# Shared expert of a mixture-of-experts block: three fp32r products, copies behind the scores, router ahead of gate/up, two stores issued by Pool

## The diff under test

The shared gate/up product of tiles 2 to 7 (not of 0 and 1) and the shared down product of all tiles become three fp32r products each: high by high, high by low, low by high. ScalarE copies the high parts of the tokens behind each tile's scores and those of the weights at the end of the first loop and in turn 1 of the second; VectorE subtracts for the low parts. The parts of the tokens lie where the down weights of the routed experts are loaded and where their low gate/up part is written, and the high part of the shared gate/up weights lies where expert 1's gate/up weights land, so these loads now wait for the last shared gate/up product. The down product and its sum run one turn later. The router's product stands in front of the gate/up product of tiles 0 and 1. The last two stores are issued by GpSimd and have a semaphore of their own.

```diff
@@ SyncE
             sp.wait_ge(s["xo_done"], 2 * NT)
-            for e in range(NGU):
-                load_gu(sp, e, e)
+            load_gu(sp, 0, 0)
+            gu_in(sp, 0, 0)
+            sp.wait_ge(s["sh_done"], NT)
+            load_gu(sp, 1, 1)
             for e in range(NDN):
                 load_dn(sp, e, e)
-            for e in range(NGU):
-                gu_in(sp, e, e)
+            gu_in(sp, 1, 1)
             for e in range(NDN - 1):
                 dn_in(sp, 1, e)
-            for j in range(NT - 2, NT):
-                store_acc(sp, j)
@@ GpSimd
+            for j in range(NT - 2, NT):
+                store_acc(pool, j)
             gather(pool, 4, 0, last_token)
@@ TensorE
+                tile = slice(P * i, P * i + P)
+                if i < WHOLE:
+                    for k in range(KD):
+                        mm = pe.matmul(ps[i % 2][:, :], h2T[:, k, tile], wshgu_sb[:, :, k, :], start=(k == 0), stop=(k == KD - 1))
+                else:
+                    pe.wait_ge(s["h2T_lo_ready"], i - WHOLE + 1)
+                    for k in range(KD):
+                        if i == WHOLE and k % 2 == 0:
+                            pe.wait_ge(s["sg_w_lo"], k // 2 + 1)
+                        for j, (xp, wp) in enumerate(((h2T_hi, wsg_hi), (h2T_hi, wsg_lo), (h2T_lo, wsg_hi))):
+                            mm = pe.matmul(ps[i % 2][:, :], xp[:, k, tile], wp[:, :, k, :], start=(k == 0 and j == 0), stop=(k == KD - 1 and j == 2))
...
-                if NT <= i < NT + 2:
-                    shared_gu(i - NT)
                 if i >= 3:
...
                     mm.then_inc(s["r_done"], 1)
-            for i in range(NT + 1):
+                if NT <= i < NT + 2:
+                    shared_gu(i - NT)
+            for i in range(NT + 2):
...
-                    pe.wait_ge(s["shT_ev"], j + 1)
+                if i >= 2:
+                    j = i - 2
+                    pe.wait_ge(s["shT_lo"], j + 1)
+                    pe.wait_ge(s["sd_w_lo"], KF)
                     for n in range(2):
                         if j >= 1:
                             pe.wait_ge(s["acc_ready"], 2 * (j - 1) + n + 1)
...
                         for k in range(KF):
-                            mm = pe.matmul(ps[2 + n][:, :], hsT2[j % 2][:, P * k:P * k + P], wshd_sb[:, k, 512 * n:512 * n + 512],
-                                           start=(k == 0), stop=(k == KF - 1))
+                            for p, (hp, wp) in enumerate(((sT_hi, wsd_hi), (sT_hi, wsd_lo), (sT_lo, wsd_hi))):
+                                mm = pe.matmul(ps[2 + n][:, :], hp[j % 2][:, P * k:P * k + P], wp[:, k, 512 * n:512 * n + 512],
+                                               start=(k == 0 and p == 0), stop=(k == KF - 1 and p == 2))
@@ ScalarE
+                if t == NT + 1:
+                    for i in range(4):
+                        act.activation(wsg_hi[:, :, 2 * i:2 * i + 2, :], wshgu_sb[:, :, 2 * i:2 * i + 2, :], ACT.Copy).then_inc(s["sg_w_hi"], 1)
...
+                    if j >= WHOLE:
+                        act.activation(h2T_hi[:, :, P * j:P * j + P], h2T[:, :, P * j:P * j + P], ACT.Copy).then_inc(s["h2T_hi_ready"], 1)
...
+                if i == 1:
+                    for k in range(KF):
+                        act.activation(wsd_hi[:, k, :], wshd_sb[:, k, :], ACT.Copy).then_inc(s["sd_w_hi"], 1)
                 if i >= 1:
...
-                    act.activation(hsT2[j % 2], ps[7][:, 0:F], ACT.Copy).then_inc(s["shT_ev"], 1)
-                if 2 <= i < NT:
-                    store_acc(act, i - 2)
+                    act.activation(sT_hi[j % 2], ps[7][:, 0:F], ACT.Copy).then_inc(s["shT_hi"], 1)
+                if i >= 3:
+                    store_acc(act, i - 3)
                 if i == NT - 1:
                     act.wait_ge(s["acc_first"], 16 * NT // 2)
                     first_block(act, 0, 0, None, split_hi, range(PIECES))
...
-            act.wait_ge(s["acc_out"], 16 * NT // 2)
+            act.wait_ge(s["acc_out"], 32)
+            act.wait_ge(s["acc_tail"], 32)
@@ VectorE
+            def lower(j):
+                dve.wait_ge(s["r_done"], j + 1)
+                dve.wait_ge(s["h2T_hi_ready"], j - WHOLE + 1)
+                cols = slice(P * j, P * j + P)
+                dve.tensor_tensor(h2T_lo[:, :, cols], h2T[:, :, cols], h2T_hi[:, :, cols], ALU.subtract).then_inc(s["h2T_lo_ready"], 1)
...
                     route(dve, step, i - 3)
+                if i >= WHOLE + 4:
+                    lower(i - 4)
...
-            for t in range(NT + 1):
+            for t in range(NT + 2):
...
+                if t == 0:
+                    route(dve, step, NT - 2)
+                    dve.wait_ge(s["sh_done"], WHOLE)
+                    for i in range(4):
+                        dve.wait_ge(s["sg_w_hi"], i + 1)
+                        dve.tensor_tensor(wsg_lo[:, :, 2 * i:2 * i + 2, :], wshgu_sb[:, :, 2 * i:2 * i + 2, :], wsg_hi[:, :, 2 * i:2 * i + 2, :],
+                                          ALU.subtract).then_inc(s["sg_w_lo"], 1)
+                if 1 <= t <= NT:
+                    j = t - 1
+                    dve.wait_ge(s["shT_hi"], j + 1)
+                    dve.wait_ge(s["r_done"], NT)
+                    dve.tensor_tensor(sT_lo[j % 2], ps[7][:, 0:F], sT_hi[j % 2], ALU.subtract).then_inc(s["shT_lo"], 1)
+                if t == 1:
+                    for k in range(KF):
+                        dve.wait_ge(s["sd_w_hi"], k + 1)
+                        dve.tensor_tensor(wsd_lo[:, k, :], wshd_sb[:, k, :], wsd_hi[:, k, :], ALU.subtract).then_inc(s["sd_w_lo"], 1)
+                if t in (2, 3):
+                    lower(NT - 4 + t)
...
-                if t < 2:
-                    route(dve, step, NT - 2 + t)
+                if t == 1:
+                    route(dve, step, NT - 1)
                 if t == 3:
                     tables()
...
                 if t == NT:
                     dve.wait_ge(s["sh_done"], NT)
                     first_block(dve, 0, 0, None, split_lo, range(PIECES))
-                if t >= 1:
-                    j = t - 1
+                if t >= 2:
+                    j = t - 2
                     for n in range(2):
                         dve.wait_ge(s["shd_done"], 2 * j + n + 1)
                         dve.tensor_tensor(x2[:, j, 512 * n:512 * n + 512], ps[2 + n][:, :], x2[:, j, 512 * n:512 * n + 512], ALU.add
```

More of the change, by code:

```diff
@@ L38 @@
 PLACE_STEPS = 3
+WHOLE = 2
 PER_STEP = 22
@@ L176, in build @@
         half_all = slot_mem[:, 1024:1024 + 2 * (MAXBLK + 8)].bitcast(I32)
+        h2T_hi = parts("h2T_hi", 8192, 8192).rearrange("p (k t) -> p k t", k=KD)
+        h2T_lo = parts("h2T_lo", 16384, 8192).rearrange("p (k t) -> p k t", k=KD)
+        wsg_hi = parts("wsg_hi", 4096, 4096).rearrange("p (g k f) -> p g k f", g=2, k=KD)
+        wsg_lo = parts("wsg_lo", RING, 4096).rearrange("p (g k f) -> p g k f", g=2, k=KD)
+        wsd_hi = parts("wsd_hi", 32896, 2048).rearrange("p (k n) -> p k n", k=KF)
+        wsd_lo = parts("wsd_lo", RING + 4096, 2048).rearrange("p (k n) -> p k n", k=KF)
+        sT_hi = [parts(f"sT_hi{i}", 36992 + F * i, F) for i in range(2)]
+        sT_lo = [parts(f"sT_lo{i}", RING + 6144 + F * i, F) for i in range(2)]
         hs2 = [bias_t[:, 1536 + F * i:1536 + F * (i + 1)] for i in range(2)]
@@ L218, in build @@
             xo_done x2_ready h2_out h2_T h2T_evA h2T_evD r_done scores_ready
-            sh_done shs_ready shh_ready shT_done shT_ev shd_done acc_ready
+            sh_done shs_ready shh_ready shT_done shT_hi shT_lo h2T_hi_ready h2T_lo_ready sg_w_hi sg_w_lo sd_w_hi sd_w_lo shd_done acc_ready
             rt_step sel_ready sum_ready cum_done blk_done tab_ready
             tail_ready idx_ready pair_ready pair_done tok_w_out xg_in0 xg_in1 xg_in2 xg_in3 xT_done xT_hi xT_lo gu_done silu_ready hs_ready
-            dn_hi_ready dn_lo_ready hsT_done hsT_hi_ready hsT_lo_ready y_done y_evA y_evD y_outA y_outD to_ready gl0 gl1 dl0 dl1 dl2 dl3 gu_here dn_here w_hi_ready w_lo_ready acc_first acc_out weight_ready""".split()}
+            dn_hi_ready dn_lo_ready hsT_done hsT_hi_ready hsT_lo_ready y_done y_evA y_evD y_outA y_outD to_ready gl0 gl1 dl0 dl1 dl2 dl3 gu_here dn_here w_hi_ready w_lo_ready acc_first acc_out acc_tail weight_ready""".split()}
         w_in_k = w_in.rearrange("(k p) n -> p k n", p=P)
@@ L596, in store_acc @@
             eng.wait_ge(s["acc_ready"], 2 * (j + 1))
-            eng.dma_start(out_t[j], x2[:, j, :]).then_inc(s["acc_first" if j < NT // 2 else "acc_out"], 16)
+            eng.dma_start(out_t[j], x2[:, j, :]).then_inc(s["acc_first" if j < NT // 2 else "acc_out" if j < NT - 2 else "acc_tail"], 16)
         def all_blocks(eng, nblk, body):
@@ L857, in body @@
                 for n, (copy, done) in enumerate((("y_evA", "y_outA"), ("y_evD", "y_outD"))):
-                    pool.wait_ge(s["acc_out"], 16 * NT // 2)
+                    pool.wait_ge(s["acc_out"], 32)
+                    pool.wait_ge(s["acc_tail"], 32)
```

(26 more changed lines are left out.)

## The program it belongs to

```python
def moe_ffn(h, w_router, router_bias, w_gate, w_up, w_down, w_sh_gate, w_sh_up, w_sh_down):
    hf = h.reshape(n, d)
    scores = jax.nn.sigmoid((hf @ w_router).astype(jnp.float32))
    ...
    _, idx = lax.top_k(masked, TOP_K)                      # 8 of 64 experts for each token
    ...
    def expert_block(args):                                # 128 slots of one expert
        tok, w, e = args
        xb = h_pad[tok]
        y = (jax.nn.silu(xb @ w_gate[e]) * (xb @ w_up[e])) @ w_down[e]
        return y * w[:, None].astype(y.dtype)
    ...
    routed = jax.ops.segment_sum(yb.reshape(n_slots, d), slot_tok, num_segments=n + 1)[:n]
    shared = (jax.nn.silu(hf @ w_sh_gate) * (hf @ w_sh_up)) @ w_sh_down
    return (routed + shared).reshape(b, s, d)

x = x + merged @ w_o[l]
x = x + moe_ffn(rms_norm(x, norm_ffn_g[l]), ...)
```

## Where the time went without the edit

| | before |
|---|---|
| median of 3 runs | 1814.74 us (1811.28 to 1815.86) |
| profiled execution: its time, its span | 1809.5 us, 1807.7 us |
| PE busy | 1716.1 us, 95% of the span |
| DVE busy | 1213.3 us, 67% |
| ACT busy | 838.1 us, 46% |
| POOL busy | 455.5 us, 25% |
| granted TensorE clock, mean | 0.99 |

### One profiled run, no edit

One profiled execution on the slowest core, in us unless ns is written; L12 is line 12 of the kernel. 1 busy time (PEld: TensorE's weight loads), 2 busy tenths in 40 slices (PEclk: granted clock), 3 DMA queues, 4 the chain that ended last, 5 costly groups with the idle time before them and its releaser, 6 DMA issues.

```text
span 1807.7 us, 30930 instructions
## 1 busy us (share of the span) xinstructions
PE 1716.1 (95%) x7987; PEld 1317.3 (73%) x7988; DVE 1213.3 (67%) x2080; ACT 838.1 (46%) x1370; POOL 455.5 (25%) x303
## 2 busy tenths in 40 slices
PE   6999998899999999999899998999999999998998
PEld 5788865687788845544687776787878878876776
DVE  5388668686422214549777888767777787788774
ACT  5212337612511112200556667655565665676663
POOL 0000000000000000000244455455445454453454
PEclk9999989999999999999999999999999999999999
DMA  4311111011133041320688999988798899899983
GB/s 160 94 47 47 41 30 42 7 52 37 36 109 101 18 158 60 153 107 35 215 275 280 300 315 365 324 256 280 218 293 272 286 289 288 278 346 343 312 263 44
DMA packets 112616, 324.25 MB, mean 179 GB/s; under 512 B 20592, under 2 KB 53488, under 8 KB 87600
## 3 DMA queue, kind: packets, MB, share of 16 engines
q1 hardware_dynamic: 69104, 242.94, 35.6%
q0 software_dynamic: 41440, 73.23, 18.1%
q10 hardware_dynamic: 2016, 7.34, 1.0%
HBM read 299.58 MB, written 56.89 MB: 197 GB/s over the span
## 4 chain that ended last, share of the span: by engine, by line
PE 72%; DMA 9%; ACT 5%; DVE 5%; issue 5%; DVEq 1%; ACTq 1%; SPq 0%; POOL 0%; POOLq 0%
PE ps L430 19%; PE ps L986 15%; PE ps L450 8%; DMA main<-w_up 7%; PE ps L1015 6%; PE ps L899 5%; PE ps L930 5%; PE ps L417 4%; PE ps L912 2%; PE ps L1004 2%; ACT w_hi L472 2%; PE ps L1074 1%; DVE w_lo L478 1%; PE ps L437 1%; PE ps L382 1%
## 5 line engine op out<-in xcount | busy, mean ns | idle before, releaser
L478 DVE TENSOR_TENSOR w_lo<-main,w_hi (+1 forms) x256 | 301.9, 1222 | 95.5 <-ACT w_hi L472 93.7
L430 PE MATMUL ps<-w_hi,x_hi 128*128 (+1 forms) x752 | 303.8, 404 | 8.6 <-issue 7.7
L472 ACT ACTIVATE w_hi<-main (+1 forms) x256 | 257.1, 1064 | 90.1 <-SPq L307 53.4
L430 PE MATMUL ps<-w_hi,x_lo 128*128 (+1 forms) x752 | 294.7, 392 | 0.0
L430 PE MATMUL ps<-w_lo,x_hi 128*128 (+1 forms) x752 | 294.4, 392 | 0.0
L864 POOL DMA_INDIRECT out<-slot_mem,rest x92 | 165.9, 1803 | 157.5 <-DMA out<-rest 75.3
L864 POOL DMA_INDIRECT out<-rest x92 | 168.7, 1834 | 131.0 <-DMA out<-slot_mem,rest 64.3
L328 POOL DMA_INDIRECT rest<-h_rows,rest x97 | 114.4, 1179 | 267.7 <-DVE rest L733 67.4
L430 PEld LDWEIGHTS ps<-w_hi,x_hi 128*128 128x128 f32 x752 | 142.3, 189 | 44.0 <-issue 17.4
L430 PEld LDWEIGHTS ps<-w_hi,x_lo 128*128 128x128 f32 x752 | 142.0, 189 | 30.5
L430 PEld LDWEIGHTS ps<-w_lo,x_hi 128*128 128x128 f32 x752 | 142.6, 190 | 27.0
(11 more groups left out here) (260 smaller groups left out, 3086.3 us busy)
## 6 DMA issues: line engine op xcount, KB each, us to landing
main<-w_gate SPq DMA_DIRECT2D x64, 1024.0 KB, 6.9
main<-w_up SPq DMA_DIRECT2D x64, 1024.0 KB, 10.2
main<-w_down SPq DMA_DIRECT2D x64, 1024.0 KB, 12.7
g_raw<-w_in SPq DMA_DIRECT2D x16, 512.0 KB, 3.8
x_first<-x SPq DMA_DIRECT2D x8, 512.0 KB, 7.7
ag_raw<-w_in SPq DMA_DIRECT2D x8, 512.0 KB, 7.1
wo_sb<-w_o SPq DMA_DIRECT2D x1, 4096.0 KB, 15.1
main<-x SPq DMA_DIRECT2D x8, 512.0 KB, 3.3
```

The lines of the kernel that those rows point to most:

```text
L430: mm = pe.matmul(ps[2 + par][:, :], xp[:, cols], gu_cols(wp, e, k), start=(k == 0 and i == 0), stop=(k == KD - 1 and i == 2))
L472: act.activation(w_hi[:, bass.ds((e % 2) * GU + j * PIECE, PIECE)], raw_gu[:, bass.ds((e % NGU) * GU + j * PIECE, PIECE)], ACT.Copy).then_ ...
L478: dve.tensor_tensor(w_lo[:, bass.ds((e % 2) * GU + j * PIECE, PIECE)], raw_gu[:, bass.ds((e % NGU) * GU + j * PIECE, PIECE)], w_hi[:, bass ...
```

## On the chip

New time over old: 1.0084, so slower.

| | before | changed | ratio, 95% interval |
|---|---|---|---|
| first timing, 6 and 6 runs | 1814.19 us | 1829.19 us (1822.52 to 1832.48) | 1.0084 [1.0065, 1.0102] |
| timed again, 22 and 12 runs | 1817.02 us | 1820.18 us (1814.33 to 1824.06) | 1.0017 [0.9998, 1.0036] |
| profiled execution of the first timing: time, span | 1809.5, 1807.7 us | 1828.6, 1826.8 us | |

The change made the kernel slower by 15 us in the first timing. In the second it was slower by about 3 us, and the interval does not exclude no change. The runs of one kernel within a timing lie 6 to 20 us apart.

What follows compares the result with a forecast made beforehand. TensorE and VectorE were taken to bound the shared stage alternately. First routed product about 5 us later, stores about 1 us, routed blocks unchanged: about +6 us, giving 1820.5 us, range 1811 to 1827.

Steps and rivals of the forecast that it cites:

- Late weight loads have slack: Routed experts' weights, now loaded after the last shared gate/up product: claimed to have slack, with no time charged.
- The routed blocks keep their pace: Routed experts' blocks after the shared expert's stage: claimed to run at the same pace, adding nothing to about +6 us.
- The saving on TensorE comes to nothing: Shared gate/up and down: at most 16 us of TensorE removed; in the three turns with pairs the saving becomes waiting.
- The idling: Ahead of the first split gate/up product: TensorE idles some 6 us, waiting for route 6 and the weight subtraction.
- The turns with pairs: Shared stage's three turns with one-hot pairs: VectorE sets their length, 12.4 us against 11.9 to 12.7 before.
- The tables 2 to 3 us later: VectorE's tables in the shared expert's stage: claimed to begin 2 to 3 us later than before.
- The order on VectorE at the end: Shared stage's end: expert 0's low split (4.35 us) precedes tile 6's sum, costing 3 us; first routed product about 5 later.
- Stores by GpSimd: Stores issued by Pool at the shared stage's end: claimed to hold expert 1's split about 1 us more.

## Afterwards

### Why the prediction was wrong

The prediction was 1820.5 us, slower by about 6 us, with 1827 us as its upper bound. The timing took 1829.19 us against 1814.19. The main cause that the runs show is that the routed experts start later: their first down product starts at 895.8 us and not at 887.5. That is 8.3 us, where the prediction had 6 (5 for the first routed product and 1 for the stores). Two holds are stacked there. One is an order on VectorE that makes the last shared down product wait; it alone holds the chain of waits in the changed kernel's own trace. The other is 6 MB of routed weights that now load after the last shared gate/up product; it shows when the first is gone. With the order alone put right the first routed down product started at 899.5 us, 12.0 us later than before the change. With the order left as it is and the weights loaded early again, for which the shared gate/up product went back to float32 whole, it started at 893.7 us, 6.2 us later. With both holds taken out in this way it started at 890.7 us, and the kernel took 1814.7 us, beside 1817.0 for the kernel before and 1820.2 for the changed one in the same timing.

Two steps of the prediction failed, each priced at nothing: "Late weight loads have slack", which is the second hold, and "The routed blocks keep their pace", which is the part that took the first timing past 1827 us. The cause of that part, 6.7 of the 15 us, stays open.

- **The saving on TensorE comes to nothing.** The prediction priced 16 us less of products and set against it some 6 us of idling ahead of the first split gate/up product, and one-hot pairs on VectorE that turn the saving into waiting. The outcome held: the last shared gate/up product ended at 860.3 us against 860.5, although gate/up took 5.5 us and down 2.7 us a tile at full clock. The idling was 6.0 us. The turns with pairs were shorter than the 12.4 us forecast: two of them took 22.7 us (832.04 to 854.74), and 25.1 us before the change (828.45 to 853.59). What the prediction left out is the clock. Between 740 and 900 us TensorE worked for 27 us at half clock (1.2 GHz, not 2.4), and for 3.4 us before; half of the difference, some 12 us, is an estimate of the most that this took back, and its busy time over the whole span did not fall (1718.3 and 1716.1 us). No run separates this from the waiting for VectorE. With the gate/up product whole again and all else as changed, the first routed down product started 2 us earlier, not later. On the price: the Trainium skill, "FP8 and Floating Point Precision", section "TensorE Precision Notes", says that true FP32 takes four passes through the array. An estimate from that is that three products take 0.75 of the time. The rows have 5.49 / 6.92 = 0.79 for gate/up and 2.77 / 3.70 = 0.75 for down, and the rows count.
- **The tables 2 to 3 us later.** They were: the pairs began at 820.30 us and not at 817.64.
- **The order on VectorE at the end.** The prediction put the low split of expert 0 ahead of the sum of tile 6, and the first routed product 5 us later. The mechanism held and the size was short: it came 7.7 us later. TensorE waited 4.6 us, and the down product behind that ran at half the clock, 5.3 us for 2.7, the eight transposes 1.9 us for 1.1. With the sum of tile 6 put ahead of the split the wait went and the first routed product started 4.1 us earlier.
- **"Late weight loads have slack."** This step failed. The weights land in time, which was all that it looked at. But the DMA engines are full with them (share 1.02, 419 to 425 GB/s from 865 to 885 us, against 0.42 to 0.57), and the last stores of the shared sum, which ScalarE must see landed before its first routed silu, take 9.8 us and not 3.1. In the changed kernel this hold ends just before the other: the last store landed at 886.2 us, and the first routed gate/up product ended at 887.6. So it added nothing in that trace, but removing the other hold alone gained nothing either: with the sum of tile 6 put first, the last store took 13.9 us and the routed down product started at 899.5 us. With three of the four down weights held back as well, that store took 6.9 us. In the kernel before, late loads alone cost 6.0 us of time and put the routed down product 8.8 us back, but by another way: there SyncE issues the last stores behind its waits for these weights, the last one at 881.4 us and not at 871.5, and it then took 4.5 us. The Trainium skill, "DMA: Bandwidth & Descriptors", section "Queues, rings and completion order", says that each DMA engine goes round between the queues that have work, a packet at a time. That a store of 0.5 MB slows beside 6 MB of loads on another queue agrees with that; that it slows threefold is measured here and does not follow from it.
- **Stores by GpSimd.** The prediction charged them 1 us. They cost nothing that shows: with SyncE issuing them again, behind its wait for weights, the last two went out at 883.4 and 883.8 us and the routed down product started at 898.8, against 895.8 and 897.8 in the two traces of the changed kernel.
- **"The routed blocks keep their pace."** In the first trace they did not: from the first routed down product to the end it took 931.0 us against 920.2. But this length changes with the execution. It was 922.4 us in a second trace of the same kernel. It was 920.8 us with the late loads alone in the kernel before, 922.5 us in the changed kernel with the sum of tile 6 put first, and 928.0 to 931.8 us in the traces of the five other variants, two of which load their weights early. So it does not go with either hold. The second timing of the changed kernel was 1.0017 [0.9998, 1.0036] of the kernel before, against 1.0084 in the first. That it gave 1820.18 us, next to the 1820.5 us forecast, is in part luck: it stands 3 us above the kernel before and not 6, and in its trace the first routed down product starts 10.3 us late and not 6. So 8.3 us of the first 15 are located in the trace; the other 6.7 lie in the routed blocks of that timing, and no run shows their cause.

### What to carry to other kernels

A load that moves to later costs not only when its data are late: look at what else is on the DMA engines in that stretch, above all at small stores whose landing somebody waits for, and at what the engine that waits for the load would have issued next. Before freeing a buffer for copies, ask which prefetch it displaces. When two waits end within a few microseconds of each other, removing one can show nothing (here the time was 1825 us, between the two timings of the changed kernel), so test them together before calling either harmless.

### What the runs showed of the hardware

- A 0.5 MB store landed in 3.1 us beside a DMA share of 0.57, and in 9.8 to 15.9 us beside a share of 1.0 (9.8 is the median of two in the changed kernel, 13.9 and 15.9 the two of the variant with the sum of tile 6 put first). All transfers together reached 425 GB/s. The Trainium skill, "DMA: Bandwidth & Descriptors", section "Where 436 GB/s comes from", names 435 GB/s as the ceiling of the memory ports, and the trace comes within 3% of it. The same section says that about 358 GB/s binds transfers between HBM and SBUF; the 419 to 425 GB/s here, mostly loads from HBM, lie above that, and the measurement decides.
- The clock was granted at half (1.2 GHz, not 2.4) for 37.5 us between 740 and 900 us in the changed kernel and for 3.4 us before; TensorE was busy for 134.0 of these 160 us and for 145.5 before. One such stretch began at 869 us, with TensorE idle from 866.3 to 870.9; another at 756.4 us, behind 3 us in which TensorE did little but eight transposes, and there the router's product ran in front of gate/up: 3.68 us for 1.75, gate/up 8.40 for 6.9. In the kernel before, with gate/up in front and much the same idling ahead of it, that stretch ran at full clock. Why the order mattered there is open.
- The time of one and the same kernel shifted from 1829.2 to 1820.2 us between two timings while the kernel before stayed at 1814.2 and 1817.0. A difference of 6 us in one timing of this kernel is not safely one of the change.
